# Values product with V stationary and turned output in both attentions, with raw rows turned at the entry of grouped attention

## The chip, the cores and the metric

The kernel runs on one core of one Trainium2 chip. The metric is the device time of one execution in microseconds. Matrix products run on TensorE, elementwise work on VectorE, ScalarE and GpSimd, and most transfers are issued by SyncE's queue. In rows of a profile they are PE (its weight loads PEld), DVE, ACT, POOL and SP or SPq.

## The reference

A trunk of two layers in fp32 on 768 rows of width 1024: a prompt of 256 rows and a sample of 512, which attend each within themselves. Layer 0 is multi-head latent attention (16 heads), layer 1 grouped-query attention (16 query heads, 8 key-value heads of 128); behind each stands a mixture of 16 experts. A final norm gives both outputs.

```python
def _block_attention(q, k, v, scale):              # for each block of 128 queries
    sc = jnp.einsum('bqkgd,bskd->bkgqs', qi, k) * scale
    p = jax.nn.softmax(sc, axis=-1).astype(v.dtype)
    return jnp.einsum('bkgqs,bskd->bqkgd', p, v)

def _gqa_axial(h, w_qkv, g_qn, g_kn, w_o, row, col):
    proj = h @ w_qkv                               # q | k | v
    q = _axial_rope(_rms(q, g_qn), row, col)
    k = _axial_rope(_rms(k, g_kn), row, col)
    return _block_attention(q, k, v, HD ** -0.5) @ w_o

for i in range(DEPTH):
    x = x + mixer_i(_rms(x, g_attn[i]))            # i = 0 latent, i = 1 grouped
    x = x + _ec_moe(_rms(x, g_ffn[i]), ...)
return _rms(x, g_final)
```

`_rms` divides a row by the root of its mean square and multiplies by the gain.

## The kernel before, in words

The program is a row of stages, one after the other: latent attention (A, tiles named a_), its output block (O0, names o_), the experts of layer 0 (names m_), grouped attention (B, names b_), its output block (O1, names o_ too), the experts of layer 1, the final norm. Rows go in six tiles of 128. Each engine has its own instruction list, written out in the code; semaphores join the lists, and nothing else orders them. fp32 operands of the large products are split in a high and a low part of a faster type (fp32r), and three products (high·high, low·high, high·low) are summed.

**Attention.** `Core` holds what both attentions share. A unit is one head with two query tiles and its keys: two key tiles in the prompt, four in the sample. A group is two heads, six units; there are eight groups, `loop_groups` runs the middle ones in a loop. For unit n: `pe_scores` (A) or `pe_scores_of_parts` (B) puts the scores in PSUM, `dve_max` finds maxima, `act_exp` the exponentials and their sums, `pe_turn` transposes them, `act_copy` and `dve_copy` each bring one query tile's half to SBUF, `pe_pv` multiplies with V, and `dve_out` multiplies the result by 1/sum (`dve_rinv`) on its way to an output buffer that is stored once a group (`store`). In the product the turned probabilities are stationary and V moves, one query tile after the other, so the result has queries on partitions. Between the turn and the product of a unit TensorE projects one tile of the next group (`project` in B, L1102). In B, after the third and fifth unit, ScalarE (`split_high`, L948) and VectorE (`split_low`, L1018) split half of the weights of the group after next.

**Entry of B.** `InputNorm` loads the rows of x; ScalarE sums squares, GpSimd makes 1/root, VectorE applies it and the gain (L155), TensorE turns the normed rows (L175), ScalarE copies (L138), VectorE makes the low part (L167). The first group's weights are loaded and split there too, and the rotary tables are made by GpSimd (L908, L913).

**Output blocks.** For tile i, `load_o` loads the attention's rows, TensorE turns them (`turn_o`, L1490), ScalarE and VectorE make high and low parts (`copy_oT`, `low_oT`, L1366), TensorE projects in four parts (`project`), VectorE adds the residual (`add`), norms (`normalise`, L1387), SyncE stores acc and xn (`store`), TensorE turns xn (`turn_x`, L1518), VectorE copies it (`copy_xT`, L1390), TensorE makes the router's logits (`route`, L1525). In O1 a row has 2048 elements and comes in two halves. On TensorE the turn of tile i+1's input and of tile i-1's xn stand inside tile i's projection, and `route(i-1)` before its last part.

The order of SyncE's list in an output block, on which the buffers depend:

```python
for i in range(TILES):
    if i + 2 < TILES:
        load_o(i + 2)
    ...
    store(i)
    if i + 2 < TILES:
        load_x(i + 2)
```

## Time and profile before

| what | us |
|---|---|
| median of 3 runs | 2410.26 |
| lowest and highest run | 2408.37, 2411.53 |
| span of the profiled execution | 2406.4 |
| TensorE busy in it | 2205.8 (92%) |
| VectorE, ScalarE, GpSimd busy | 1613.7, 1261.6, 545.4 |

The profile lists of the profiled execution its span, from the first to the last instruction; its whole time is not listed apart, so the runs' median stands for it. The stages lie in the span so: A 0 to 376, O0 to 496, experts to 1080, B to 1588, O1 to about 1796, experts to 2383, final norm to the end. A row of a timeline gives the start from the span's start, how long it lasted, engine, line, operation, operands as output<-inputs, shapes and count; in brackets how long the engine stood idle before it and what ended that. The granted clock is the share of TensorE's full speed in a stretch.

### The profile page before, as it was taken

The numbers are of one execution on the slowest core, as the hardware profiler recorded it, in microseconds if no ns is written. First come the engines' busy times: TensorE is split into PE (matmuls) and PEld (weight loads), VectorE is DVE, ScalarE is ACT, GpSimd is POOL, SyncE is SP. The second block draws the span as 40 slices with busy tenths as digits, with TensorE's granted clock in tenths as the row PEclk, the third lists the DMA queues.
The fourth block names the chain that finished last, engine by engine and source line by source line (L and its number), as shares of the span: only waits on it lengthen the run. The fifth ranks groups of instructions, "written<-read, shape, count | busy, mean of one in ns | idle before, by whom it ended". The sixth has DMA issues, their size and how long they took to land. (4 is left out here: it accounts for less than half of the span.)

```text
span 2406.4 us, 32340 instructions
## 1 busy us (share of the span) xinstructions
PE 2205.8 (92%) x11028; PEld 1677.9 (70%) x11028; DVE 1613.7 (67%) x1832; ACT 1261.6 (52%) x1486; POOL 545.4 (23%) x430
## 2 busy tenths in 40 slices
PE   8899998969999999977899999969969999999993
PEld 5677776747777777746788888757756777777772
DVE  3566664578888888855566566552258888888883
ACT  3444443157777777743443434341107777777772
POOL 1100000012234233205232222200000332344222
PEclk9999998979999999987999999989979999999997
DMA  7000004769999999934111112152169999999983
GB/s 264 1 14 8 13 14 156 280 228 378 385 385 378 396 382 383 351 95 135 36 49 49 49 48 61 56 191 88 70 245 342 382 381 389 390 380 383 393 295 126
DMA packets 169530, 520.40 MB, mean 216 GB/s; under 512 B 11808, under 2 KB 49440, under 8 KB 169184
## 3 DMA queue, kind: packets, MB, share of 16 engines
q1 hardware_dynamic: 162272, 494.05, 54.4%
q0 software_dynamic: 7168, 25.17, 4.5%
q8 instruction: 55, 0.90, 0.2%
q14 instruction: 35, 0.29, 0.0%
HBM read 481.43 MB, written 37.75 MB: 216 GB/s over the span
## 5 line engine op out<-in xcount | busy, mean ns | idle before, releaser
L1764 DVE TENSOR_TENSOR m_w_lo<-s_raw,m_w_hi 128x2048 fp32r<-128x2048 f32 x384 | 865.9, 2288 | 144.6 <-ACT m_w_hi L1713 143.0
L1713 ACT ACTIVATE m_w_hi<-s_raw 128x2048 fp32r<-128x2048 f32 x384 | 731.1, 1916 | 175.9 <-PE m_ps_down L1809 77.3
L1807 PE MATMUL m_ps_gate<-m_w_hi,m_xeT_hi 128*96 128x512 f32 x512 | 206.0, 402 | 3.8 <-DVE m_xeT_lo L1770 3.8
L1807 PE MATMUL m_ps_down<-m_w_hi,m_hidT_hi 128*96 128x512 f32 x512 | 203.9, 398 | 3.8 <-DVE m_hidT_lo L1770 3.8
L1809 PE MATMUL m_ps_gate<-m_w_hi,m_xeT_lo 128*96 128x512 f32 x512 | 204.3, 399 | 0.0
L1809 PE MATMUL m_ps_down<-m_w_hi,m_hidT_lo 128*96 128x512 f32 x512 | 204.1, 399 | 0.0
L1807 PE MATMUL m_ps_up<-m_w_hi,m_xeT_hi 128*96 128x512 f32 x512 | 203.9, 398 | 0.0
L1684 POOL DMA_INDIRECT acc<-m_ye,m_row_scatter x32 | 47.0, 1469 | 688.4 <-ACT m_ye L1730 688.4
L1809 PE MATMUL m_ps_up<-m_w_hi,m_xeT_lo 128*96 128x512 f32 x512 | 202.7, 396 | 0.0
L1808 PE MATMUL m_ps_gate<-m_w_lo,m_xeT_hi 128*96 128x512 f32 x512 | 202.5, 395 | 0.0
L1808 PE MATMUL m_ps_down<-m_w_lo,m_hidT_hi 128*96 128x512 f32 x512 | 202.3, 395 | 0.0
L1808 PE MATMUL m_ps_up<-m_w_lo,m_xeT_hi 128*96 128x512 f32 x512 | 200.8, 392 | 0.0
L1680 POOL COPY m_row_scatter<-s_row_of 96x1 uint32 (+1 forms) x32 | 181.8, 5681 | 46.2 <-DMA acc<-m_ye,m_row_scatter 46.2
L1114 PE MATMUL b_ps_projected<-b_w_hi,b_xnT 128*128 128x512 f32 x384 | 159.1, 414 | 2.5 <-DVE b_w_lo L1020 2.5
L1116 PE MATMUL b_ps_projected<-b_w_hi,b_xnT_lo 128*128 128x512 f32 x384 | 154.3, 402 | 0.0
L1115 PE MATMUL b_ps_projected<-b_w_lo,b_xnT 128*128 128x512 f32 x384 | 154.1, 401 | 0.0
L1511 PE MATMUL o_ps_y<-o_w_lo,o_oT_hi 128*128 128x512 f32 x288 | 115.2, 400 | 0.0
L961 ACT ACTIVATE s_raw<-b_ps_projected 128x384 f32<-128x384 f32 x48 | 23.5, 490 | 168.7 <-PE b_ps_projected L1116 168.7
L1807 PEld LDWEIGHTS m_ps_down<-m_w_hi,m_hidT_hi 128*96 128x96 f32 x512 | 83.5, 163 | 39.9 <-DVE m_hidT_lo L1770 4.1
L1807 PEld LDWEIGHTS m_ps_gate<-m_w_hi,m_xeT_hi 128*96 128x96 f32 x512 | 83.6, 163 | 38.0 <-DVE m_xeT_lo L1770 4.4
L1808 PEld LDWEIGHTS m_ps_down<-m_w_lo,m_hidT_hi 128*96 128x96 f32 x512 | 83.8, 164 | 36.7 <-issue 0.2
L921 POOL TENSOR_TENSOR s_raw<-s_raw,b_minus_half 128x3 f32<-128x3 f32 x48 | 41.1, 856 | 300.6 <-DVE s_raw L1030 300.5
(228 smaller groups left out, 4200.4 us busy)
## 6 DMA issues: line engine op xcount, KB each, us to landing
s_raw<-in_w_gate SPq DMA_DIRECT2D x128, 1024.0 KB, 7.6
s_raw<-in_w_up SPq DMA_DIRECT2D x128, 1024.0 KB, 7.3
s_raw<-in_w_down SPq DMA_DIRECT2D x128, 1024.0 KB, 7.8
s_raw<-in_w_qkv_b SPq DMA_DIRECT2D x16, 512.0 KB, 5.8
s_raw<-in_w_qkv_b SPq DMA_DIRECT2D x32, 256.0 KB, 6.1
s_raw<-in_w_o_b SPq DMA_DIRECT2D x1, 8192.0 KB, 23.2
acc<-o_x SPq DMA_DIRECT2D x12, 512.0 KB, 2.6
xn<-o_xn SPq DMA_DIRECT2D x12, 512.0 KB, 3.0
```

The costliest lines, as they stand in the source:

```text
L921: pool.tensor_tensor(rstd[:, t % 2, :], mean[:, t % 2, :], half[:, :], ALU.pow).then_inc(rstd_ready, 1)
L1114: pe.matmul(out, xnT[:, k, at], w_hi[:, slot, k, :], start=(k == 0), stop=False)
L1115: pe.matmul(out, xnT[:, k, at], w_lo[:, slot, k, :], start=False, stop=False)
L1116: last = pe.matmul(out, xnT_lo[:, k, at], w_hi[:, slot, k, :], start=False, stop=(k == KD - 1))
L1511: pe.matmul(y_ps[:, n, :], high, w_lo[:, k, cols], start=False, stop=False)
L1680: pool.tensor_copy(row_scatter[:, :], shared.row_of[:, bass.ds(e, 1)]).then_inc(scatter_rows_ready, 1)
L1684: pool.indirect_dma_start(out=io.acc, out_offset=bass.IndirectOffsetOnAxis(ap=row_scatter[:, :], axis=0), in_=ye[:, :], in_offset=None, co ...
L1713: act.activation(hi[:, split, :, :].rearrange("p k n -> p (k n)"), raw[:, slot, :], ACT.Copy).then_inc(hi_ready, 1)
L1764: dve.tensor_tensor(lo[:, split, :, :].rearrange("p k n -> p (k n)"), raw[:, slot, :], hi[:, split, :, :].rearrange("p k n -> p (k n)"), A ...
L1807: pe.matmul(out[:, cols], left_hi[:, k, :], hi[:, split, kk, cols], start=(k == 0), stop=False)
L1808: pe.matmul(out[:, cols], left_hi[:, k, :], lo[:, split, kk, cols], start=False, stop=False)
L1809: last = pe.matmul(out[:, cols], left_lo[:, k, :], hi[:, split, kk, cols], start=False, stop=(k == KD - 1))
```

## The change

Six things change.

1. `pe_pv` makes V stationary and moves the turned probabilities of both query tiles at once; the result has V's columns on partitions and 256 queries. In B both operands are split in high and low parts and three products are summed (`act_copy` copies all of the unit, then `dve_copy` subtracts; `values_low` makes V's low part).
2. The weighting by 1/sum is done on the probabilities before they are turned, by GpSimd (`pool_scale`), two products a unit. `dve_out` becomes one copy.
3. The output is stored per unit, through two buffers, into an o_a or o_b that is laid out turned.
4. The output blocks load it turned: `turn_o` goes, and `load_o(i + 2)` moves behind `store(i)` and waits for the product that used its buffer.
5. B's entry turns raw x. The norm's gain is multiplied into the weights when they are split, one fused step per 128 rows; 1/root is applied when a projection leaves PSUM. The first group's weights and the tables are loaded during the last expert of layer 0, and split at its end.
6. In B the load of the output weights stands behind the stores of the last group but one.

The core of the diff:

```diff
     def pe_turn(self, pe, n, unit, ident):
         for j in range(2):
-            pe.wait_ge(self.exp_done, 2 * n + j + 1)
-            wait(pe, self.out_done, 2 * n - 1 + j)
+            pe.wait_ge(self.scaled, 2 * n + j + 1)
+            if j == 1:
+                wait(pe, self.out_done, n)
...
+        pe.wait_ge(self.copied_act, n + 1)
+        pe.wait_ge(self.copied_dve, n + 1)
+        for k in range(nk):
...
+            pe.matmul(self.pv, v_of(key + k), self.probsT[:, :, k, :], start=first, stop=False)
+            pe.matmul(self.pv, v_of(key + k), self.probsT_lo[:, :, k, :], start=False, stop=False)
+            last = pe.matmul(self.pv, v_lo_of(key + k), self.probsT[:, :, k, :], start=False, stop=final)
...
+    def pool_scale(self, pool, n, unit):
+        for j in range(2):
+            probs = self.probs[:, unit % 2, j, 0:nk * P]
+            pool.wait_ge(self.rinv_done, 2 * n + j + 1)
+            pool.tensor_tensor(probs, probs, self.rinv[:, unit % 2, j:j + 1].to_broadcast([P, nk * P]),
+                               ALU.mult).then_inc(self.scaled, 1)
...
+    def dve_out(self, dve, g, n, unit, first):
+        dve.wait_ge(self.pv_done, n + 1)
+        if not (first and unit < 2):
+            dve.wait_ge(self.stored[unit % 2], 8 * (g * NU + unit - unit % 2))
+        dve.tensor_copy(self.out[:, unit % 2, :, :], self.pv).then_inc(self.out_done, 1)
...
@@ gqa_block, SyncE
-            sp.wait_ge(proj_done, NU * GROUPS)
-            sp.dma_start(shared.w_o_b, io.w_o_b[0].rearrange("(k p) n -> p k n", p=P)).then_inc(shared.w_o_landed, 16)
-            core.store(sp, GROUPS - 2, 0)
-            core.store(sp, GROUPS - 1, 1)
+                for unit in range(NU):
+                    core.store(sp, g * NU + unit, unit, slice(0, HD), bass.ds(g * 2 + UNITS[unit][1], 1))
+                if isinstance(g, int) and g == GROUPS - 2:
+                    sp.wait_ge(proj_done, NU * GROUPS)
+                    sp.dma_start(shared.w_o_b, io.w_o_b[0].rearrange("(k p) n -> p k n", p=P)
+                                 ).then_inc(shared.w_o_landed, 16)
...
@@ gqa_block, ScalarE and VectorE
+                for k in range(h * HALF_K, (h + 1) * HALF_K):
+                    last = act.activation(w_hi[:, slot, k, :], w_raw[:, slot, k, :], ACT.Copy, scale=g_in[:, k:k + 1])
...
+                for k in range(h * HALF_K, (h + 1) * HALF_K):
+                    last = dve.scalar_tensor_tensor(out=w_lo[:, slot, k, :], in0=w_raw[:, slot, k, :],
+                                                    scalar=g_in[:, k:k + 1], in1=w_hi[:, slot, k, :],
+                                                    op0=ALU.mult, op1=ALU.subtract)
...
@@ output_block
             def load_o(i):
-                for q in range(i * HALVES, (i + 1) * HALVES):
-                    wait(sp, oT_done, q - 1)
...
+                wait(sp, y_done, 2 * i - 2)
+                sp.dma_start(o_in[:, i % 2, :, :], o_dram[ORDER[i]]).then_inc(o_landed[i % 2], 16)
...
             for i in range(TILES):
-                if i + 2 < TILES:
-                    load_o(i + 2)
...
                 store(i)
                 if i + 2 < TILES:
+                    load_o(i + 2)
                     load_x(i + 2)
...
-                if i + 1 < TILES:
-                    turn_o(i + 1)
```

SyncE's list in O0, from the stores of the first tile to those of the second (acc and xn are the stores, o_o_in the attention's output, o_x the residual rows, s_raw the first experts' weights), before:

```order
L1251 DMA o_o_in<-o_a 128x1024 x2
L1266 DMA acc<-o_x 128x1024
L1268 DMA xn<-o_xn 128x1024
L1261 DMA o_x<-in_x_sample 128x1024
L1947 DMA s_raw<-in_w_gate 128x2x1024
L1947 DMA s_raw<-in_w_up 128x2x1024
L1251 DMA o_o_in<-o_a 128x1024
L1266 DMA acc<-o_x 128x1024
L1268 DMA xn<-o_xn 128x1024
```

and of the change:

```order
L1337 DMA o_o_in<-o_a 128x1024
L1351 DMA acc<-o_x 128x1024
L1353 DMA xn<-o_xn 128x1024
L1337 DMA o_o_in<-o_a 128x1024
L1346 DMA o_x<-in_x_sample 128x1024
L2034 DMA s_raw<-in_w_gate 128x2x1024
L2034 DMA s_raw<-in_w_up 128x2x1024
L1351 DMA acc<-o_x 128x1024
L1353 DMA xn<-o_xn 128x1024
```

Before, the loads of tiles 1 and 2 stand ahead of tile 0's stores; now only tile 1's does, and tile 2's stands right behind the xn store.

VectorE's list in a step of B that begins behind a weight split (b_w_lo or s_w_qkv_lo; L1041 and L1045, now L1125 and L1129, are the rotation), before:

```order
L1020 TENSOR_TENSOR b_w_lo<-s_raw,b_w_hi 128x2048
L292 COPY s_raw<-b_ps_probsT 128x512
L297 RECIPROCAL b_rinv<-b_rowsum 128x2
L1041 TENSOR_TENSOR s_raw<-b_normed,b_tables 128x6x32 x2
L1045 TENSOR_TENSOR b_normed<-s_raw 128x384
L1027 TENSOR_REDUCE s_raw<-s_raw 128x3
```

and of the change:

```order
L1090 SCALAR_TENSOR_TENSOR s_w_qkv_lo<-s_raw,s_g_attn_b,s_w_qkv_hi 128x512 x4
L330 TENSOR_TENSOR b_probsT_lo<-b_ps_probsT,b_probsT_hi 128x1024
L319 RECIPROCAL b_rinv<-b_rowsum 128x1 x2
L1125 TENSOR_TENSOR s_raw<-b_normed,b_tables 128x6x32 x2
L1129 TENSOR_TENSOR b_normed<-s_raw 128x384
L1111 TENSOR_REDUCE s_raw<-s_raw 128x3
```

The rotation keeps its place, behind a split in four parts and a subtraction of the whole unit in place of a copy of half of it.

SyncE's list at the end of B, before:

```order
L319 DMA o_b<-s_raw 128x6x256
L889 REGISTER_ALU
L889 COMPARE_AND_BRANCH
L894 DMA s_raw<-in_w_o_b 128x16x1024
L319 DMA o_b<-s_raw 128x6x256 x2
```

and of the change:

```order
L355 REGISTER_ALU
L355 COMPARE_AND_BRANCH
L346 DMA o_b<-s_raw 128x2x128 x6
L939 DMA s_raw<-in_w_o_b 128x16x1024
L346 DMA o_b<-s_raw 128x2x128 x6
```

The load of 8 MB stood ahead of the stores of the last two groups; it now stands between them, and the last group's six stores follow it.

## Rows read from the trace of the kernel before

**Rows 1.** Table by stages: length, busy us of PE, PEld, DVE, ACT, POOL, clock, DMA.

```profile
378.00:505.00 127.00, 97.47 (x496) 81.04 (x496) 67.42 (x120) 24.23 (x30) 6.24 (x16) 0.84 0.59 212
...
1077.00:1135.00 58.00, 37.23 (x152) 29.91 (x153) 27.30 (x27) 20.13 (x34) 30.35 (x37) 0.73 0.48 152
...
1565.00:1650.00 85.00, 64.50 (x331) 53.45 (x332) 40.29 (x53) 30.73 (x44) 0.85 (x3) 0.88 0.45 162
...
1650.00:1790.00 140.00, 126.78 (x609) 106.31 (x607) 43.53 (x70) 12.15 (x17) 3.70 (x10) 0.93 0.38 142
```

**Rows 2.** Timeline of TensorE in A: start, length, engine, line, operation, operands, [idle before].

```profile
346.12 1.08 PE L220 MATMUL a_ps_scores<-a_kT,a_qT 96*128 96x256 f32 x4
...
361.45 2.01 PE L253 MATMUL a_ps_probsT<-a_V,a_probsT_sb 128*128 128x64 f32 x16 [0.34 <-ACT a_probsT_sb L273]
```

**Rows 3.** Two lines of GpSimd in B: durations in ns, first and last start.

```profile
L924 POOL TENSOR_TENSOR b_normed<-s_raw x48: 827/829/1683, 1120.0 to 1557.1; 128x384 f32<-128x384 f32 x48
...
L908 POOL TENSOR_TENSOR b_tables<-s_raw x3: 1836/1838/3528, 1096.1 to 1108.6; 128x768 f32<-128x768 f32 x3
```

**Rows 4.** Timeline of one tile of O0, all engines

```profile
401.14 1.28 DVE L1387 SCALAR_TENSOR_TENSOR o_xn<-o_x,o_rstd,o_gain 128x1024 f32<-128x1024 f32 x1 [2.27 <-POOL o_rstd L1313]
...
402.46 0.33 SPq L1268 DMA_DIRECT2D xn<-o_xn  x1
...
403.53 1.04 PE L1495 MATMUL o_ps_oT<-s_ident,o_o_in 128*128 128x128 f32 x8
...
404.60 1.03 ACT L1325 ACTIVATE o_oT_hi<-o_ps_oT 128x1024 fp32r<-128x1024 f32 x1 [4.54 <-PE o_ps_oT L1495]
...
405.66 1.23 DVE L1366 TENSOR_TENSOR o_oT_lo<-o_ps_oT,o_oT_hi 128x1024 fp32r<-128x1024 f32 x1 [3.23 <-ACT o_oT_hi L1325]
...
408.16 1.93 PE L1533 MATMUL o_ps_router_a<-o_w_router,o_xnT 128*128 128x16 f32 x16
```

**Rows 5.** Transfers issued in O0: operation, count, KB each, median us to landing

```profile
o_x<-in_x_sample SPq DMA_DIRECT2D x4, 512.0 KB, 4.7
```

**Rows 6.** The buffer o_in, all its loads

```profile
DMA to landing us min/median/max: 3.5/4.0/10.8
```

**Rows 7.** Timeline at the entry of B

```profile
1083.13 1.06 ACT L129 ACTIVATE s_raw<-s_raw 128x1024 f32<-128x1024 f32 x1 [12.94 <-DMA s_raw<-acc]
...
1095.73 0.76 PE L1114 MATMUL b_ps_projected<-b_w_hi,b_xnT 128*128 128x512 f32 x1 [0.92 <-DVE b_w_lo L1020]
```

**Rows 8.** Timeline of TensorE in a step of B's loop

```profile
1316.31 1.95 PE L253 MATMUL b_ps_probsT<-b_V,s_raw 128*128 128x128 f32 x16
...
1318.02 0.37 PE L233 MATMUL b_ps_scores<-b_qkT_hi 128*128 128x256 f32 x1
...
1318.22 0.28 PE L234 MATMUL b_ps_scores<-b_qkT_lo,b_qkT_hi 128*128 128x256 f32 x1
...
1318.34 0.28 PE L235 MATMUL b_ps_scores<-b_qkT_hi,b_qkT_lo 128*128 128x256 f32 x1
...
1325.27 0.49 PE L1127 MATMUL b_ps_projected<-s_ident,b_normed 128*128 128x128 f32 x3
```

**Rows 9.** Timeline of VectorE in the same step

```profile
1320.71 2.28 DVE L1020 TENSOR_TENSOR b_w_lo<-s_raw,b_w_hi 128x2048 fp32r<-128x2048 f32 x1
...
1324.21 0.56 DVE L1045 TENSOR_TENSOR b_normed<-s_raw 128x384 f32<-128x384 f32 x1
```

**Rows 10.** Timeline of SyncE's queue in B's tail

```profile
1557.12 26.97 SPq L319 DMA_DIRECT2D o_b<-s_raw  x2
```

**Rows 11.** Tensor o_b, all its stores and loads

```profile
DMA to landing us min/median/max: 3.5/4.0/22.5
```

**Rows 12.** Timeline of VectorE in O1, the second addition of three tiles

```profile
1722.33 0.69 DVE L1375 TENSOR_TENSOR o_x<-o_x,o_ps_y 128x512 f32<-128x512 f32 x1 [2.04 <-PE o_ps_y L1512]
...
1753.19 0.69 DVE L1375 TENSOR_TENSOR o_x<-o_x,o_ps_y 128x512 f32<-128x512 f32 x1 [2.04 <-PE o_ps_y L1512]
...
1778.64 0.69 DVE L1375 TENSOR_TENSOR o_x<-o_x,o_ps_y 128x512 f32<-128x512 f32 x1 [2.04 <-PE o_ps_y L1512]
```

More of the change, by code:

```diff
@@ L286, in dve_max, with dve_rinv @@
                           ALU.mult).then_inc(self.negmax_done, 1)
+    def dve_rinv(self, dve, n, unit):
+        wait(dve, self.scaled, 2 * n - 2)
+        for j in range(2):
+            dve.wait_ge(self.exp_done, 2 * n + j + 1)
+            dve.reciprocal(self.rinv[:, unit % 2, j:j + 1], self.rowsum[:, unit % 2, j:j + 1]).then_inc(self.rinv_done, 1)
     def dve_copy(self, dve, n, unit):
@@ new lines, in dve_out, with store @@
+    def dve_out(self, dve, g, n, unit, first):
[3 more added lines that the diff above has]
+        dve.tensor_copy(self.out[:, unit % 2, :, :], self.pv).then_inc(self.out_done, 1)
+    def store(self, sp, n, unit, rows, place):
+        tile, _ = UNITS[unit]
+        sp.wait_ge(self.out_done, n + 1)
+        sp.dma_start(self.o_dram[tile:tile + 2, rows, place, :].rearrange("t p k n -> p (t k) n"),
+                     self.out[:, unit % 2, :, :]).then_inc(self.stored[unit % 2], 16)
@@ L475, in _, with step @@
                     pool.wait_ge(w_ukv_landed, 16)
-                    stage(0)
+                    stage_keys(0)
+                    stage_queries(0, 0)
+                    stage_queries(0, 1)
                 c_scale(t)
-            stage(1)
-            with pool.Fori(2, GROUPS) as g:
-                stage(g)
+            stage_keys(1)
+            stage_queries(1, 0)
+            stage_queries(1, 1)
+            core.pool_scale(pool, 0, 0)
+            def step(g, slot, first, last):
+                for unit in range(NU):
+                    if not (last and unit == NU - 1):
+                        core.pool_scale(pool, g * NU + unit + 1, (unit + 1) % NU)
+                    if isinstance(g, int) and g >= GROUPS - 2:
+                        continue
+                    if unit == 2:
+                        stage_keys(g + 2)
+                    if unit in (3, 4):
+                        stage_queries(g + 2, unit - 3)
+            loop_groups(pool, step)
         @block.scalar
@@ L669, in step @@
                     core.dve_copy(dve, n, unit)
-                    core.dve_rinv(dve, n, unit)
+                    if not (last and unit == NU - 1):
+                        core.dve_rinv(dve, n + 1, (unit + 1) % NU)
                     if not last:
                         piece(g + 1, 1 - slot, unit)
-                    core.dve_out(dve, g, n, unit, slot, first or (isinstance(g, int) and g < 2))
+                    core.dve_out(dve, g, n, unit, first)
                     if not (last and unit >= NU - 2):
@@ L936, in _, with step @@
                 table(h)
-                norm.pool_tile(pool, 2 + h, half[:, 0:1])
-            norm.pool_tile(pool, TILES - 1, half[:, 0:1])
+                x_scale(h)
             pool.wait_ge(tables_ready, 5 * 3)
             for t in range(TILES):
+                if t + 3 < TILES:
+                    x_scale(t + 3)
                 tile(t, t)
-            with pool.Fori(1, GROUPS) as g:
-                for t in range(TILES):
-                    tile(g * NU + t, t)
+            core.pool_scale(pool, 0, 0)
+            def step(g, slot, first, last):
+                for unit in range(NU):
+                    if not (last and unit == NU - 1):
+                        core.pool_scale(pool, g * NU + unit + 1, (unit + 1) % NU)
+                    if not last:
+                        tile(g * NU + NU + unit, unit)
+            loop_groups(pool, step)
         @block.scalar
@@ L1080, in step @@
                     core.dve_copy(dve, n, unit)
-                    core.dve_rinv(dve, n, unit)
+                    if not (last and unit == NU - 1):
+                        core.dve_rinv(dve, n + 1, (unit + 1) % NU)
                     if unit == 0:
@@ L1104, in project @@
                 if isinstance(g, int) and g == 0:
[L1105 to L1107 removed]
+                    pe.wait_ge(x_split, t + 1)
+                    wait(pe, v_split, m - 1)
                 else:
@@ L1117, in project, with turn_x @@
                 last.then_inc(proj_done, 1)
+            def turn_x(t):
+                pe.wait_ge(x_landed[t % 4], 16 * (t // 4 + 1))
+                wait(pe, x_split, t - 1)
+                for k in range(KD):
+                    last = pe.transpose(x_turns[:, t % 2, k // 4, k % 4, :], x[:, t % 4, k * P:(k + 1) * P],
+                                        shared.ident[:, :])
+                last.then_inc(x_turned, 1)
             def turn(g, t, banks):
```

366 lines of the change are left out of this document (203 added, 163 removed).

## Prediction

> **What bounds the kernel now.** I read the table by stages first. The mixtures of experts keep TensorE busy nearly all the time, and the change leaves their arithmetic alone. TensorE waits in four stretches: the first output block (97.5 us busy of 127, granted clock 0.84 of full speed), the entry of grouped attention (37.2 of 58, 0.73), that attention's tail (64.5 of 85) and the second output block (126.8 of 140) [rows 1]. Then I read the timelines of these stretches, looking for what ends each wait of TensorE. In the two attentions' loops TensorE is nearly full: there only its own passes, or a producer that comes too late, count. In the output blocks and at the seams it is a chain of transfer, ScalarE and VectorE. Latent attention is A below, grouped attention B, their output blocks O0 and O1.
>
> The rows come from one execution with a span of 2406.4 us; the runs' median is 2410.26, so 3.9 us lie around the span. I carry these over and add the sum of the differences to the median.
>
> **A: +5 us (0 to +12).** The passes cost the same. Before, 16 passes of 64 columns for a unit of four key tiles show 2.01 us; four of 256 fp32 columns, as in the scores, show 1.08 [rows 2], so eight about 2.0. The weighting by 1/sum moves from VectorE's scaling of the output to two GpSimd products ahead of the turn. Width 512 is not shown; 829 ns for 384 and 1838 for 768 [rows 3] put one between 1.1 and 1.2 us, a pair at 2.4. In the loop a unit's exponentials end a step (over 5 us) ahead of its turn, and GpSimd does little else: hidden. In the last group no projection hides anything, and the product waits for both copies of the turned probabilities, VectorE's coming behind its maxima. Today the wait is 0.34 for ScalarE's alone [rows 2]. I put 0.7 more on each of six units, and 0.8 on the loop's start. Zero if VectorE's copy is in time; 12 if each of the last units waits for most of a pair.
>
> **O0: +14 us (+7 to +27).** The turns of the attention's output go, 1.04 us a tile with its tail beside the next turns [rows 4]: 0.9 won. But on SyncE's queue the load of tile i+2 moves from ahead of tile i's stores to behind them, and ahead of the x load and the weights. Follow a tile: the xn store is issued from 402.46 to 402.8 [rows 4], then the load. The x load issued at that spot takes 4.7 to land [rows 5]: 407.5. ScalarE's copy, 1.03: 408.5. VectorE's subtraction, 1.23: 409.8 [rows 4]. Queued behind it on VectorE is the copy of the turned x, of the same width, 1.2: 411.0. The router's passes wait for that copy; they began at 408.16 [rows 4] and could now begin at 407.3. So 3.7 lost and 0.9 won, +2.8 on each of tiles 2 to 5: 11.2. With the fastest landing of this buffer, 3.5, a tile loses 1.6; with the slowest, 10.8 [rows 6], 8.9. I take 4.7, since it is the same size from the same spot. The stage's clock of 0.84 shows that pauses are paid for twice: 1 us more a tile; less 1.2 for the first tile, whose turns go too. Sum +14.
>
> **Entry of B: -10 us (-14 to -4).** Before, x is there at 1083.1, when ScalarE squares it, and the first projection starts at 1095.73 [rows 7]: norm, turn, copy, subtraction and the weights' split lie between. After, raw x is turned when it lands, and the first weights are split in the last expert. With the lengths of the same forms, eight turns at 1.04, or twice that at half the clock, copy 1.03, subtraction 1.23 [rows 4], it starts at 1087.6: 8.1 earlier. Five more tiles without VectorE's norm give some 2. The splits lie beside the last expert's passes, in pauses of ScalarE and VectorE; the qkv weights and tables (3 MB) replace 4 MB of expert weights that are no longer read there. If that cover fails they cost some 4 us, hence the upper end with the second gain gone.
>
> **B's loop: -3 us (-12 to +6).** A wide unit holds TensorE from 1316.31 to 1318.02, 1.71 us; after, 12 passes of 256 columns at the 0.12 between 1318.22 and 1318.34 [rows 8]: 1.40. That is -0.31, half of it for a narrow unit, -1.5 a group, -10.8 over seven. Against it stands VectorE. The weight split, 2.28 us in one piece [rows 9], becomes four fused steps. A fused step of 1024 shows 1.28 [rows 4]; four of 512 I put at 0.69 each, 2.76, with its overhead. Ahead of the rotation also comes a subtraction of 1024 (1.23) where a copy of 512 was, and the subtraction for V. The rotation, which ended at 1324.8 [rows 9] for turns at 1325.27 [rows 8], is then 1.0 to 1.3 later: 0.7 too late, in the 12 steps with a split: +8. At the lower end VectorE's slack covers it; at the upper one all 42 steps lose some 0.4. GpSimd's pair has over 2 us of slack here by the estimate above.
>
> **B's tail: +14 us (+5 to +20).** Six units without projections: ScalarE copies all 1024 elements, and only then VectorE subtracts, so each unit's chain grows by about 1.5, less what the maxima hide: +7. Then the stores: each unit stores alone into two buffers, so unit 2's copy-out waits for unit 0's store, and that stands behind the 8 MB load of the output weights, which is issued at the same moment as before and whose queue the last group's stores now join. Today the two stores issued from 1557.12 on [rows 10] meet the same load, and the slowest transfer took 22.5 us instead of 4.0 [rows 11]: landing at 1579.6. Unit 2 wants to copy out at about 1573: +7. The lower end is the chain at 5 and no stall.
>
> The Trainium skill ("DMA: Bandwidth & Descriptors", Queues, rings and completion order) says that each DMA engine consumes its descriptors in ring order. That is the stall just told; the 22.5 agrees.
>
> **O1: -28 us (-33 to -20).** Here TensorE turns sixteen blocks a tile in two halves, and waits for VectorE between them. Tiles are 30.9 apart (1722.33 to 1753.19); the last, with nothing left to turn, takes 25.45 [rows 12]. Without turns all should come to some 25.2: -5.7 on three tiles, -4.5 on each of two, -2 at the start. The load that moved behind the stores has time here: lengths as in O0, copy and subtraction doubled, put the turned x about 16 us after the additions, and the router's passes stand 17.8 after them. At the upper end that slack is missed by 2 on four tiles.
>
> **Sum:** 5 + 14 - 10 - 3 + 14 - 28 = -8, so 2402 us.
>
> **Rivals.**
> *GpSimd becomes the bound (slower).* Each unit's turn waits for two products there. For it: the same kind went from 829 to 1683 ns, and from 1838 to 3528 [rows 3], in single cases. Against it: the medians are the low values. It decides from about 1.8 us a product, when exponentials, reciprocals and pair fill a step of A. At 2.6 it adds 1.6 us to some 32 units, less -8 elsewhere: 2402 + 45 = 2447 us. Chance 0.09.
> The Trainium skill ("GPSIMD Engine Reference", 8. Key points) says GpSimd shares its SBUF interfaces with VectorE and contends with instructions of two SBUF inputs. The high values of the rows fit it; by this rule the products beside B's weight splits alone would double, some 24 in all.
>
> *The gain is eaten.* O0's loads land in 8 instead of 4.7 beside the experts' weights (the slowest takes 10.8 [rows 6]), so O0 is +27, or every rotation in B is late, the loop at +6. Either gives 2411 to 2415, both 2424. Chance 0.25.
>
> *The moved loads do no harm.* If the stores pass the weight load and O0's loads land in 3.5, tail +5 and O0 +7: 2386 us; with a loop that keeps its gain, 2380. For it: half the transfers of o_b land within 4.0 [rows 11]. Chance 0.15.
>
> **Chances.** The forecast has 0.51, its own range 2394 to 2410. A difference within 0.2% (2405.4 to 2415.1) can't be told from none. Of the forecast 0.37 lies below that and 0.14 within, of the eaten gain 0.12 within and 0.13 above, GpSimd's 0.09 above, the harmless case's 0.15 below. Faster 0.52, same 0.26, slower 0.22. The range takes in both neighbours and stops short of GpSimd's case: 2382 to 2424.
>
> **What would show it.** In the new profile: TensorE waiting 3 to 4 us on four tiles of O0 for VectorE's copy of the turned x, behind a late load; O1's tiles 25 us apart; B's first projection 4 to 5 us after x lands; a wait for the rotation in each step with a weight split; one of about 7 us in B's last group, ended by a store; GpSimd's products near 1.2 us. Products above 1.8 in A's loop would make the forecast wrong at once; no wait in O0 or none in B's tail would put it too high.

## The result, and the profile after

The changed kernel takes 2432.77 us (median of 4 runs, 2431.86 to 2437.43) against 2410.52 for the kernel before, a ratio of 1.0102 with a 95% interval of 1.0089 to 1.0114. The forecast was 2402.0 with a range of 2382 to 2424: the sign was wrong, and the time lies outside the range.

The span of the profiled execution is 2431.1 us, 24.7 more than before. The table below cuts both spans at the same events (a stage's first and last pass on TensorE, or the addition that ends a tile) and sets each term of the forecast beside what it measured; the cuts come from the timelines of TensorE and VectorE.

| term | forecast | measured | from the cuts (before, after) |
|---|---|---|---|
| A | +5 | +13.3 | start +1.7; loop 243.4, 249.9; last group 24.6, 29.7 |
| O0 | +14 | +22.0 | seam 12.35, 10.69; six tiles 87.5, 111.1 |
| entry of B | -10 | -9.4 | to the first projection 26.7, 18.3; to the first turn -1.0 |
| B's loop | -3 | +9.6 | 404.7, 414.3 |
| B's tail | +14 | +22.5 | last group 26.2, 48.7 |
| O1 | -28 | -32.4 | seam 18.2, 12.9; tiles 177.1, 150.0 |
| both stages of experts | 0 | -1.2 | 563.5, 562.9; 562.0, 561.4 |
| sum | -8 | +24.4 | |

The two terms that were to save time came out as forecast or better. All four terms that were to cost, or to gain a little, came out 8 to 13 us too low. Of A's start, 1.2 lie between the first scores and the first turn (3.5 before, 4.6 after); the rest is not clear of chance, since with the same code there the start ends between 103.7 and 106.4 in the runs below.

The table by stages after, with the columns of [rows 1]: A's last group, the steady tiles of O0, eight us before and nine us behind one wait in it, and B's last group.

```profile
355.00:385.00 30.00, 22.58 (x99) 12.39 (x97) 13.24 (x32) 9.97 (x26) 9.34 (x10) 1.00 0.06 14
...
408.00:471.00 63.00, 51.92 (x219) 42.71 (x218) 15.07 (x15) 6.62 (x9) 2.25 (x6) 0.84 0.53 200
...
430.00:438.00 8.00, 8.00 (x41) 6.60 (x40) 1.78 (x2) 1.15 (x2) 0.76 (x2) 1.00 0.56 193
...
443.00:452.00 9.00, 9.00 (x33) 7.68 (x33) 1.38 (x2) 0.65 (x1) 0.00 (x0) 0.62 0.18 72
...
1592.00:1641.00 49.00, 28.36 (x129) 23.75 (x127) 19.09 (x38) 12.16 (x27) 11.76 (x13) 0.76 0.49 188
```

The eighth column is the granted clock. TensorE never rests in the third and fourth rows, and yet the clock is full in one and 0.62 in the other: what lies between them is the wait for the router. In the kernel before, the same tiles had no wait and the full clock:

```profile
398.00:457.00 59.00, 59.00 (x321) 49.69 (x320) 21.27 (x26) 8.96 (x13) 2.97 (x8) 1.00 0.74 276
```

**O0: the wait as forecast, the clock behind it three times as dear.** One tile of the timeline after, from the xn store to the end of the passes at half clock (start, length, engine, line, operation; in brackets the idle time before it and what ended it):

```profile
429.81 0.69 DVE L1455 TENSOR_TENSOR o_x<-o_x,o_ps_y 128x512 f32<-128x512 f32 x1 [1.80 <-PE o_ps_y L1584]
...
434.02 0.34 SPq L1353 DMA_DIRECT2D xn<-o_xn  x1
...
434.40 0.43 SPq L1337 DMA_DIRECT2D o_o_in<-o_a  x1
...
439.09 1.06 ACT L1408 ACTIVATE o_oT_hi<-o_o_in 128x1024 fp32r<-128x1024 f32 x1 [7.41 <-DMA o_o_in<-o_a]
...
440.18 1.23 DVE L1446 TENSOR_TENSOR o_oT_lo<-o_o_in,o_oT_hi 128x1024 fp32r<-128x1024 f32 x1 [6.18 <-ACT o_oT_hi L1408]
441.32 1.22 DVE L1473 COPY o_xnT<-o_ps_xT 128x1024 f32<-128x1024 f32 x1
442.59 2.98 PE L1605 MATMUL o_ps_router_a<-o_w_router,o_xnT 128*128 128x16 f32 x16 [3.61 <-DVE o_xnT L1473]
...
445.99 0.63 PE L1583 MATMUL o_ps_y<-o_w_lo,o_oT_hi 128*128 128x512 f32 x1
...
446.42 0.63 PE L1584 MATMUL o_ps_y<-o_w_hi_own,o_oT_lo 128*128 128x512 f32 x1
...
450.20 0.39 PE L1584 MATMUL o_ps_y<-o_w_hi_own,o_oT_lo 128*128 128x512 f32 x1
...
450.43 0.40 PE L1582 MATMUL o_ps_y<-o_w_hi_own,o_oT_hi 128*128 128x512 f32 x1
450.63 0.69 DVE L1455 TENSOR_TENSOR o_x<-o_x,o_ps_y 128x512 f32<-128x512 f32 x1 [1.51 <-PE o_ps_y L1584]
```

Every link of the forecast chain is there: the load lands 4.7 after its issue (434.4 to 439.1), the copy, the subtraction and the copy of the turned x follow, and TensorE waits 3.61. The four such waits are 3.4 to 4.3 long and come to 15.4. Then read the starts. Behind the wait the router's passes take 2.98 where 1.93 stood before [rows 4], and passes of 512 columns stand 0.43 apart until 449.8, then 0.23. TensorE ran at 1.2 GHz for some seven us and then at 2.4 again. The tiles are 20.8 apart (429.81 to 450.63; the others 20.6 to 21.3) where they were 14.76.

The Trainium skill ("TensorE: Matmul & The Clock Gate", HAM oscillation — how this bites in real kernels) describes this pattern: a wait for a transfer ahead of each tile, and every tile's start at the lower clock. The trace agrees, on four tiles in a row.

**A: eight wide passes are dearer than sixteen narrow ones.** A unit's product and the scores behind it in a step of the loop, before and then after:

```profile
222.19 1.89 PE L253 MATMUL a_ps_probsT<-a_V,a_probsT_sb 128*128 128x64 f32 x16
223.92 0.65 PE L220 MATMUL a_ps_scores<-a_kT,a_qT 96*128 96x512 f32 x1
```

```profile
233.44 1.94 PE L260 MATMUL a_ps_probsT<-a_probsT_sb,a_V 128*64 128x256 f32 x8
235.31 1.13 PE L222 MATMUL a_ps_scores<-a_kT,a_qT 96*128 96x512 f32 x2
```

From start to start it is 1.73 before and 1.87 after. A narrow unit shows 0.83 and 1.01. Four wide and two narrow units make 0.92 a group; the loop's groups are 0.93 longer on average (243.4 to 249.9 over seven). That the two agree is in part chance: from turn to turn a wide unit without a wait takes 6.75 (230.38 to 237.13) where it took 6.47 (225.69 to 232.16), twice the difference of the product alone, and the turn's waits for the output's copy fell from 5.3 over the loop to 1.6.

**B's loop.** TensorE's waits in the seven groups (engine and line, what ended the wait, total, times, longest), after (1177 to 1592) and then before (1153 to 1557):

```profile
PE b_ps_projected L1216 <- DVE b_normed L1129: 11.1, 16, 1.2
PE b_ps_scores L235 <- DVE b_qkT_lo L1138: 10.0, 7, 1.5
```

```profile
PE b_ps_scores L233 <- DVE b_qkT_lo L1054: 6.8, 7, 1.1
```

The rotation is late in 16 steps by 0.69 on average, where 12 steps by 0.7 were forecast. The gain that was to outweigh it is too small. A wide product after, a narrow one after and a narrow one before, each with the pass behind it:

```profile
1580.47 0.36 PE L262 MATMUL b_ps_probsT<-b_probsT_hi,b_V 128*128 128x256 f32 x1
...
1581.95 0.28 PE L235 MATMUL b_ps_scores<-b_qkT_hi 128*128 128x256 f32 x1
```

```profile
1316.41 0.36 PE L262 MATMUL b_ps_probsT<-b_probsT_hi,b_V 128*128 128x256 f32 x1
...
1317.20 0.39 PE L235 MATMUL b_ps_scores<-b_qkT_hi 128*128 128x512 f32 x1
```

```profile
1344.46 1.06 PE L253 MATMUL b_ps_probsT<-b_V,s_raw 128*128 128x128 f32 x8
1345.27 0.48 PE L233 MATMUL b_ps_scores<-b_qkT_hi 128*128 128x512 f32 x1
```

A wide product takes 1.48 where it took 1.71, 0.23 less instead of 0.31, and a narrow one 0.79 where it took 0.81, 0.02 less instead of 0.15.

**B's tail.** The stores and the first copy-out that waits for one, and then TensorE's waits for the low part between 1590 and 1642:

```profile
1593.04 0.47 SPq L939 DMA_DIRECT2D s_raw<-in_w_o_b  x1
1599.61 41.96 SPq L346 DMA_DIRECT2D o_b<-s_raw  x6
...
1617.80 0.42 DVE L338 COPY s_raw<-b_ps_probsT 128x256 f32<-128x256 f32 x1 [8.42 <-DMA o_b<-s_raw]
```

```profile
PE b_ps_probsT L262 <- DVE b_probsT_lo L330: 12.2, 5, 2.6
```

The stall behind the 8 MB load is there, 8.4 long. Beside it five units pause 1.8 to 2.6 for the copy and the subtraction, and the clock is 0.76 in the stretch; before, it was full in the last group.

**O1 and the entry.** The second addition of two tiles, as in [rows 12]: 24.96 apart, where 25.2 was forecast. And B's entry, where raw x is turned when it lands and the first projection follows 4.3 later (12.6 before, [rows 7]).

```profile
1728.29 0.69 DVE L1455 TENSOR_TENSOR o_x<-o_x,o_ps_y 128x512 f32<-128x512 f32 x1 [2.02 <-PE o_ps_y L1584]
...
1753.25 0.69 DVE L1455 TENSOR_TENSOR o_x<-o_x,o_ps_y 128x512 f32<-128x512 f32 x1 [2.01 <-PE o_ps_y L1584]
```

```profile
1117.66 3.67 PE L1204 MATMUL b_ps_scores<-s_ident,s_raw 128*128 128x128 f32 x16 [13.96 <-DMA s_raw<-acc]
...
1122.00 0.79 PE L1195 MATMUL b_ps_projected<-s_w_qkv_hi,b_xnT 128*128 128x512 f32 x1 [0.67 <-DVE b_xnT_lo L1098]
```

**GpSimd** has a product of 512 at 1.04 us (durations in ns, least, median, longest; the 96 include 32 of 256, which take 613), where 1.1 to 1.2 was the estimate. One wait of TensorE in A's loop ends with it, 2.75 at its start, and none later.

```profile
L298 POOL TENSOR_TENSOR a_probs<-a_probs,a_rinv x96: 613/1040/1042, 104.7 to 380.4; 128x512 f32<-128x512 f32 x64, 128x256 f32<-128x256 f32 x32
```

### The profile page after: what moved, and what is told of

Its sections match the earlier page's. It is cut to its first block and busy times, and to the rows that moved or that the text cites. A ratio compares the mean times of both kernels' runs of the same rounds, so it can differ in the third digit from the quotient of the medians.

```text
span 2431.1 us, 31528 instructions
## 1 busy us (share of the span) xinstructions
PE 2199.3 (90%) x10404; PEld 1618.0 (67%) x10404; DVE 1693.7 (70%) x1916; ACT 1299.2 (53%) x1528; POOL 723.7 (30%) x622
## 5 line engine op out<-in xcount | busy, mean ns | idle before, releaser
L1195 PE MATMUL b_ps_projected<-s_w_qkv_hi,b_xnT 128*128 128x512 f32 x384 | 157.9, 411 | 3.2 <-DVE b_xnT_lo L1098 1.9
L1197 PE MATMUL b_ps_projected<-s_w_qkv_hi,b_xnT_lo 128*128 128x512 f32 x384 | 153.8, 400 | 0.0
L1196 PE MATMUL b_ps_projected<-s_w_qkv_lo,b_xnT 128*128 128x512 f32 x384 | 153.4, 400 | 0.0
L298 POOL TENSOR_TENSOR a_probs<-a_probs,a_rinv 128x512 f32<-128x512 f32 (+1 forms) x96 | 84.2, 898 | 181.6 <-DVE a_rinv L319 181.6
L298 POOL TENSOR_TENSOR s_raw<-s_raw,b_rinv 128x512 f32<-128x512 f32 (+1 forms) x96 | 98.1, 1042 | 131.2 <-DVE b_rinv L319 131.2
L1034 ACT ACTIVATE s_raw<-b_ps_projected,s_raw 128x384 f32<-128x384 f32 x48 | 27.9, 582 | 164.5 <-PE b_ps_projected L1197 164.5
```

The costliest lines, as they stand in the source:

```text
L298: pool.tensor_tensor(probs, probs, self.rinv[:, unit % 2, j:j + 1].to_broadcast([P, nk * P]), ALU.mult).then_inc(self.scaled, 1)
L1195: pe.matmul(out, xnT[:, k, at], w_hi[:, slot, k, :], start=(k == 0), stop=False)
L1196: pe.matmul(out, xnT[:, k, at], w_lo[:, slot, k, :], start=False, stop=False)
L1197: last = pe.matmul(out, xnT_lo[:, k, at], w_hi[:, slot, k, :], start=False, stop=(k == KD - 1))
```

## The experiments

Each is an edit of the changed kernel unless it says otherwise. Ratios are to the kernel before on the same chip, which took 2409.8, 2407.48 and 2410.1 us in the three series (first four, next four, last two).

### O0: the load ahead of the stores

```diff
             for i in range(TILES):
+                if i + 2 < TILES:
+                    load_o(i + 2)
...
                 store(i)
                 if i + 2 < TILES:
-                    load_o(i + 2)
                     load_x(i + 2)
```

> The changed kernel (2432.8 us) with one line moved: in both output blocks the load of the attention's output for tile i+2 stands ahead of the stores of tile i again, and goes out as soon as tile i's product is done, which is 4 us before the xn store. My theory: the load behind the xn store is the whole of O0's loss. Then the 3.6 us wait of TensorE before the router's passes goes on four tiles, and with it the 7 us at half clock behind each wait; tiles in O0 go from 20.8 to about 14 apart, 27 us in all: 2406. Rival 1, the transfers beside the first experts' weights are slow wherever they are issued: the wait shrinks by at most 1 to 2 us a tile, 2422 to 2428. Rival 2, the clock falls in O0 for another reason: the wait goes but the half clock stays, 2418. O1 stays at 25 us a tile by every theory.

Measured: 2400.75 us, ratio 0.9961 (0.9949 to 0.9974), 32 below the changed kernel. O0's tiles are 13.76 apart, and the stage takes 82.1 instead of 111.1. The edit moves the load in O1 too, which takes 149.6 instead of 150.0; 1.7 more are won between O0's last addition and B.

```profile
407.00:462.00 55.00, 55.00 (x290) 46.42 (x289) 21.48 (x27) 9.11 (x13) 2.99 (x8) 1.00 0.83 305
```

No wait is left and the clock is full. So the place of one load in SyncE's list cost all that O0 lost, and also hid 5.4 us that the missing turns give (87.5 before to 82.1). This one edit turns the change from a loss into a gain.

### O0: the wait filled with idle passes

Here the load stays where the change put it. TensorE does 32 transposes that nothing uses, into a spare bank, before it waits for the router's operand of tiles 0 to 3 in O0.

```diff
                 project(i, 2)
+                if layer == 0 and 1 <= i <= 4:
+                    for k in range(32):
+                        pe.transpose(spare_ps[:, k % 4, :], ident, ident)
                 if i:
                     route(i - 1)
```

> The changed kernel with 32 transposes of the identity into an otherwise unused PSUM bank on TensorE ahead of the router's passes, in O0 on the four tiles that wait there. They add some 3.3 us of work to a wait of 3.6. If the half clock behind each wait (about 0.43 us a pass instead of 0.23, for 7 us) comes from the pause, tiles drop from 20.8 to about 17.5 apart, 11 to 13 us in all: 2421. If the low clock has another cause, nothing is won: 2432 to 2435.

Measured: 2419.95 us, ratio 1.0043 (1.0026 to 1.006). Two additions, one tile apart:

```profile
424.73 0.69 DVE L1456 TENSOR_TENSOR o_x<-o_x,o_ps_y 128x512 f32<-128x512 f32 x1 [0.63 <-PE o_ps_y L1585]
...
442.44 0.69 DVE L1456 TENSOR_TENSOR o_x<-o_x,o_ps_y 128x512 f32<-128x512 f32 x1 [0.63 <-PE o_ps_y L1585]
```

The operand comes as late as before, but the tile takes 17.7 instead of 20.8. This splits the loss: 13.76 for the work alone (the experiment before), 3.9 for the wait, and 3.1 for the clock behind it (3.0 to 3.5 in three of the four tiles). The next tile shows where the filling failed: its router waited 0.91 behind the idle passes, and the clock was 0.66 soon after (the tile ends at 462.43, 20 later).

```profile
456.01 1.96 PE L1606 MATMUL o_ps_router_a<-o_w_router,o_xnT 128*128 128x16 f32 x16 [0.91 <-DVE o_xnT L1474]
```

```profile
458.00:463.00 5.00, 5.00 (x16) 3.96 (x16) 1.25 (x2) 0.00 (x0) 0.00 (x0) 0.66 0.01 2
```

### B's tail: the 8 MB load from another queue

```diff
@@ SyncE, in the last group but one
-                    sp.wait_ge(proj_done, NU * GROUPS)
-                    sp.dma_start(shared.w_o_b, ...)
@@ ScalarE, after its last step of that group
+                        act.wait_ge(proj_done, NU * GROUPS)
+                        act.dma_start(shared.w_o_b, ...)
```

> The changed kernel with the 8 MB load of grouped attention's output weights issued by ScalarE's queue, at the same point (last projection done), in place of SyncE's. Theory: the last group's stores wait behind it in SyncE's queue, so the 8.4 us for which VectorE waits for a store, and the slow clock behind it, go: last group from 48.7 to about 37 us, 2421. Rival, the transfer engines are simply full for 23 us and any store waits whatever its queue: the wait stays over 5 us, 2429 to 2433.

Measured: 2425.67 us, ratio 1.0062 (1.0043 to 1.0081); the last group takes 41.6 instead of 48.7. The wait for a store is gone. What is left in the group on TensorE:

```profile
PE b_ps_probsT L262 <- DVE b_probsT_lo L330: 12.2, 5, 2.6
...
PE b_ps_projected L1216 <- DVE b_normed L1129: 3.8, 1, 3.8
```

The stores of o_b that were issued while the 8 MB were on their way, here (1592 to 1615) and then in the changed kernel (1598 to 1606):

```profile
DMA to landing us min/median/max: 4.0/7.6/8.5
```

```profile
DMA to landing us min/median/max: 13.1/15.6/18.1
```

So the stall is worth 7.1, as the forecast had it (+7). The load slows the stores from the other queue too, but they land in time. The rest of the group's loss is 15.4: that half of the term was put at 7. Of it 10.7 are the pauses for the low part (12.2, where the product waited 1.5 before) and 1.3 a later rotation of the last tile (3.8, before 2.5); the other 3.4 go with a clock of 0.84 where before had the full one. The expected 37 was missed for that reason.

### B's loop: the rotation first

```diff
                     n = g * NU + unit
-                    core.dve_copy(dve, n, unit)
-                    ... (dve_rinv)
                     if unit == 0: rotate(g * NU + TILES - 1, TILES - 1)
                     elif not last: rotate(g * NU + NU + unit - 1, unit - 1)
+                    core.dve_copy(dve, n, unit)
+                    ... (dve_rinv)
```

> The changed kernel with the rotary step ahead of the subtraction of the turned probabilities and of the reciprocals in VectorE's list in B. Theory: of the loop's loss against its forecast, the wait of TensorE for the rotation (9.6 us in 14 waits between 1240 and 1535, two a group) is one part, and VectorE's order is its cause. The subtraction has 5 us to spare there, so the wait goes and nothing comes for it: a group from 58.9 to about 57.5, 9 us in all: 2424. Rival, VectorE as a whole is too full behind a split and the wait moves to the product or to the scaled probabilities: 2430 to 2435.

Measured: 2421.47 us, ratio 1.0049 (1.0032 to 1.0066). The loop takes 404.8 instead of 414.3. TensorE's waits in it, 1177 to 1581:

```profile
PE b_ps_scores L235 <- DVE b_qkT_lo L1138: 10.0, 7, 1.5
PE b_ps_probsT L249 <- DVE s_raw L338: 2.9, 14, 0.2
```

The wait for the rotation is gone, and 9.5 us with it: this was the whole loss of the loop. But the loop then stands at the 404.7 of before, where products shorter by 0.23 in four units a group and by 0.02 in two should give 0.96 x 7 = 6.7. Two other waits for VectorE take that back: the one for b_qkT_lo is 3.2 longer over the loop (10.0, before 6.8), and the turn waits 2.9 for the output's copy, where it did not before.

### The three together

The edits of the first, third and fourth experiment in one kernel.

> The changed kernel with three edits at once: the output blocks' load ahead of the stores, the output weights of B on ScalarE's queue, the rotation first in VectorE's list in B. If they act in three separate stretches they add: 2432.8 - 32 - 7 - 11 = 2382, 1.2% faster than the kernel before. Rival: they share a cause (what one frees the other had already been waiting behind), 2388 or more.

Measured: 2381.38 us, ratio 0.989 (0.9869 to 0.991). O0 takes 82.3, B's loop 404.9, the last group 37.4: the total is the expected sum, but not place by place. The last group took 41.6 with the load alone and 48.4 with the rotation alone, and both together win 4.2 more than the load. Its five pauses are the same 12.2 and the wait for the rotation falls only from 3.8 to 2.6; the clock is 0.92 in it, where it was 0.84 with the load alone (the first row; the second has all three edits):

```profile
1592.00:1634.00 42.00, 25.26 (x130) 21.30 (x129) 19.31 (x39) 12.16 (x27) 11.97 (x13) 0.84 0.55 217
```

```profile
1553.00:1591.00 38.00, 22.38 (x132) 18.72 (x130) 19.37 (x39) 12.16 (x27) 12.19 (x13) 0.92 0.62 241
```

### The last groups: scores ahead of the product

In the last group of A and of B nothing is projected. This kernel, built on the one before, has TensorE make the scores of unit n+2 ahead of the product of unit n there, beside the pause.

```diff
+                    if last and unit < NU - 2:
+                        scores(g, slot, unit + 2)
                     core.pe_pv(pe, n, unit, ...)
-                    if unit < NU - 2:
+                    if unit < NU - 2 and not last:
                         scores(g, slot, unit + 2)
```

(In B from the group's second unit on.)

> As the run with three edits, and in the last group of both attentions TensorE makes the scores of unit n+2 ahead of unit n's product instead of behind it (in B from the second unit on). Theory: in the last groups TensorE pauses about 1.3 us (A) and 2.6 us (B) in each unit while ScalarE copies and VectorE subtracts, and in B the pause also halves its clock; 1.8 us (A) and 1.4 us (B) of scores fill it. A's last group 29.7 to about 25 us, B's 41.6 to about 34: 12 us in all. Rival: GpSimd's pair of products (2.04 us) ends each unit's chain, so the next turn waits for it: the pause moves and at most 4 us are won.

Measured: 2375.91 us, ratio 0.9871 (0.985 to 0.9891), 5.5 less instead of 12. A's last group went from 29.7 to 25.9, B's from 37.4 to 35.5. In B a wait for the low part remains, 1.6 on average:

```profile
PE b_ps_probsT L262 <- DVE b_probsT_lo L330: 8.0, 5, 2.6
```

The 41.6 that the expectation started from in B was the group with the load alone; 4.2 of the expected 12 had been won by the three edits together. The scores also fill less of the pause in B than was assumed. What makes the pause is ScalarE's copy and VectorE's subtraction one after the other, which the last experiment shortens.

### A's product in split operands

Built on the kernel before: A's product as in B, three fast passes instead of one fp32 pass.

```diff
-                    core.pe_pv(pe, n, unit, lambda t: V[:, slot, t, head * DV:(head + 1) * DV])
+                    core.pe_pv(pe, n, unit, lambda t: V[:, slot, t, head * DV:(head + 1) * DV],
+                               lambda t: V_lo[:, slot, t, head * DV:(head + 1) * DV])
...
+                    dve.tensor_tensor(V_lo[:, slot, 0:PROMPT_TILES, :]..., bank[:, PROMPT:], at, ALU.subtract)
```

> As the run before it in this list, with latent attention's product in split operands too (12 passes of 256 columns in the faster type for a wide unit in place of 8 in fp32; ScalarE copies the whole unit, VectorE subtracts it and V). Theory: A's loop lost 0.97 us a group because 8 fp32 passes of 256 columns take 1.87 us where 16 of 64 took 1.73, and nothing else changed there; at the 0.12 a pass that B shows a wide unit takes 1.5, a group goes from 35.7 to about 33.9, 13 us over the loop, less some 3 for the longer copies in the last group: 10 us less than the run before. Rival: VectorE, with 1.22 us more or less in each unit, comes too late, and A's loop stays or grows.

Measured: 2393.71 us, ratio 0.9945 (0.9924 to 0.9967), 17.8 more instead of 10 less. A wait of A's loop, 230 to 350:

```profile
PE a_ps_probsT L262 <- DVE a_probsT_lo L330: 8.0, 11, 1.6
```

The rival theory held. TensorE's passes are shorter (a wide product 1.41, 246.56 to 247.97), but half the products wait for VectorE's subtraction, and a steady group takes 37.0 where it took 35.7. The same form costs little in B's loop, where a projection of some 6 us lies between turn and product; in A it is 1.6 to 2.3. The last group, with the longer copies, takes 30.3 instead of 25.9.

### GpSimd's products twice in A

```diff
             pool.wait_ge(self.rinv_done, 2 * n + j + 1)
+            if self.probsT_lo is None:
+                wait(pool, self.scaled, 2 * n + j)
+                pool.tensor_tensor(self.spare[:, 0:nk * P], probs, self.rinv[...], ALU.mult)
             pool.tensor_tensor(probs, probs, self.rinv[...], ALU.mult).then_inc(self.scaled, 1)
```

> The changed kernel with GpSimd's work per unit in A doubled: each product by 1/sum is done once more into a spare buffer, ahead of the real one, so a unit's pair takes 4 us instead of 2. Theory: in A's loop GpSimd is hidden behind the projections, with 2 to 3 us to spare, so the loop's group stays at 35.7 within 0.3 and only the last group pays some 2 us a unit: 2440 to 2447. The rival of the prediction (GpSimd is the bound in the loops): a group grows by about 2 us in each of six units, 80 us in all, 2510.

Measured: 2457.89 us, ratio 1.021 (1.0189 to 1.023), 25 more than the changed kernel, between the two expectations. A's loop takes 268.6 instead of 249.9, its last group 34.8 instead of 29.7.

```profile
PE a_ps_probsT L249 <- POOL a_probs L302: 7.2, 10, 1.2
```

With a pair of products twice as long (2.1 us more a wide unit) TensorE waits for GpSimd in some units, and a steady group grows by 2.4 instead of the 12 of a full chain. So the products are hidden in A's loop of the changed kernel, but some units have only about 0.9 to spare (2.1 less a wait of 1.2). The rival of the forecast was wrong on the price of a product and close on where it would decide.

### A's product with V moving

The change as it stands, but A's product issued as before, 16 passes of 64 columns, into a place of the turned probabilities that the next turn overwrites before anything reads it.

```diff
+        if v_lo_of is None:
+            for j in range(2):
+                for k in range(nk):
+                    last = pe.matmul(self.T[:, 0, j, 0:self.dv], self.probsT[:, j, k, :], v_of(key + k), ...)
...
+            return
```

> The changed kernel with latent attention's product issued as before it, V moving in 16 passes of 64 columns for a wide unit; the result goes to a place in PSUM that nobody reads, so the output of latent attention is left out of what is computed. All waits, copies and GpSimd's work stay. Theory: A's loop lost 0.97 us a group by its passes alone, so the group returns from 35.7 to 34.8 within 0.2, 6 to 8 us in all: 2425. Rival: the new order of waits costs it (GpSimd's weighting, the copies), and the loop stays at 35.7: 2431 to 2434. The last group's pauses are not touched by either.

Measured: 2430.26 us, ratio 1.0088 (1.0074 to 1.0102). A's loop takes 244.0, 5.9 less than with V stationary and 0.7 from before's 243.4: the loop's loss in A is the form of the product. The last group took 35.6 instead of 29.7, so A as a whole won nothing; the 2.4 by which the total fell lie in other stages, above all between B's first projection and its first turn (52.4 instead of 55.7), and no run shows why.

```profile
349.00:386.00 37.00, 28.97 (x138) 21.80 (x136) 13.69 (x32) 9.92 (x26) 9.34 (x10) 0.76 0.04 11
```

```profile
366.63 2.28 PE L260 MATMUL a_ps_probsT<-a_V,a_probsT_sb 128*128 128x64 f32 x16 [1.34 <-DVE a_probsT_sb L331]
368.69 3.73 PE L222 MATMUL a_ps_scores<-a_kT,a_qT 96*128 96x512 f32 x4
```

The pause ahead of the product is 1.34, as in the changed kernel (six pauses there of 0.87 to 1.51, here of 0.88 to 1.51), but here the clock fell, and four passes of the scores take 3.73 instead of 1.98. With the clock full in this group in one kernel and 0.76 in the other, with nearly the same pauses, a pause alone does not tell whether the clock falls.

### B's last group by halves

Built on the kernel with the scores early: in B's last group ScalarE copies one query tile's half, and VectorE subtracts it while ScalarE copies the other.

```diff
+        elif self.by_half(n):
+            act.wait_ge(self.turned, 2 * n + 1)
+            act.activation(self.probsT[:, 0, 0:nk, :], self.T[:, 0, 0:nk, :], ACT.Copy).then_inc(self.half_act, 1)
+            act.wait_ge(self.turned, 2 * n + 2)
+            act.activation(self.probsT[:, 1, 0:nk, :], self.T[:, 1, 0:nk, :], ACT.Copy).then_inc(self.copied_act, 1)
...
```

> As the run with the scores early, and in B's last group ScalarE copies and VectorE subtracts the turned probabilities of one query tile while the other's is turned and copied. Theory: the rest of the loss in B's tail is the chain turn, copy of 1024 (1.02 us), subtraction of 1024 (1.23) in a row, TensorE waiting 1.2 to 2.6 us for it in each unit; by halves the chain is 0.8 to 0.9 shorter, 5 units: 4 us, 2372. Rival: GpSimd's pair or the stores end the units: within 1 us of the run it starts from.

Measured: 2372.04 us, ratio 0.9844 (0.983 to 0.9857). The group takes 32.2 instead of 35.5, and the wait for the low part falls from 8.0 to 4.7:

```profile
PE b_ps_probsT L263 <- DVE b_probsT_lo L343: 4.7, 5, 1.9
```

This is the lowest median: 1.6% below the kernel before, 61 us below the change as it came. The intervals of the last two versions overlap (0.983 to 0.9857 and 0.985 to 0.9891), so the last step is shown by its group more than by the total. All of its five edits move instructions or split one; none touches what the change computes.

## Why the prediction was wrong

The waits that the forecast named all came, and no rival decided alone. The sum failed because three costs were too small and one gain too large, all on the same side.

- **The step that failed most, B's loop (-3 forecast, +9.6 measured): "-0.31, half of it for a narrow unit, -1.5 a group, -10.8 over seven".** The +8 for the late rotation was near (9.5, by moving it), though it came in 16 steps and not in 12. The gain it was set against was not there: 0.23 a wide product and 0.02 a narrow one make 6.7 over the loop, and two other waits for VectorE took 6.1 of them, so the loop with the rotation in time stands where it stood before. The spacing of 0.12 was read correctly [rows 8], but the first pass of a row of them takes 0.20 there already (1318.02 to 1318.22), and the narrow unit was taken as half of the wide one without a row. And a faster TensorE meets VectorE's results earlier than they come.
- **"The passes cost the same" (A, +5 and +13.3).** The 2.01 of [rows 2] was the product of the last group behind a wait, and it was compared by its length with an estimate of 2.0. In the loop the old form lasts 1.89 and the new 1.94, but from start to start they take 1.73 and 1.87, and seven groups at 0.93 make 6.5. The experiment with V moving gave 5.9 of it back. The last group (+5.1) was near its 4.2.
- **"The stage's clock of 0.84 shows that pauses are paid for twice: 1 us more a tile" (O0, +14 and +22.0).** The chain came out link by link, 3.4 to 4.3 of wait a tile. The stage's 0.84 says nothing of a pause in a tile: from 398 to 472 the kernel before had the full clock, and 0.75 and 0.52 at the stage's ends (378 to 398 and 472 to 505). Seven us at 1.2 GHz do the work of three and a half, and the clock term is 3.0 to 3.5 a tile, shown by the filled wait; 2 more on four tiles is 8 to 9 us.
- **"So each unit's chain grows by about 1.5, less what the maxima hide: +7" (B's tail, +14 and +22.5).** The stall was right: 7.1 against +7 when the load went to another queue. The rest was 15.4. The pauses for the low part are 12.2, some 2.4 in each of five units since nothing hides the copy, and the forecast had no term for the clock, which fell to 0.84 there even without the stall.
- **Entry of B (-10 and -9.4) and O1 (-28 and -32.4)** were near, their steps too: the tiles of O1 at 24.96, the first projection 4.3 after x lands. The seam ahead of O1 won 5.3, where 2 was put.

The rival *GpSimd becomes the bound* is out: 1.04 us a product, and one wait for it in A's loop. In B the products of 512 take 1.17 on average and 1.41 at most, not the double that the prediction worked out for those beside the weight splits. Its sum was wrong as well: 1.6 in 32 units is 51, not 45, and the harmless case with the loop's gain kept comes to 2378, not 2380. Neither decides anything. *The gain is eaten* named O0 and the rotations, as it happened, and at "both 2424" it is the nearest case. Its O0 was to come from slower loads, though; these landed in about the 4.7 that was taken. *The moved loads do no harm* is out: both harms are there.

What the range missed is that the terms were not independent. In O0 and in B's last group a chain made TensorE pause, and the clock made passes behind it dearer; A's last group paused at the full clock. One mis-sized step was at work in two terms, and the range took them as separate.

## What to carry to other kernels

Before a load is moved behind a store on a queue, follow its result to the first engine that waits, and price the wait together with the time at half clock behind it, here 3.9 and 3.1 us. Price a change of passes by the start-to-start distance in the loop where no wait stands, for the old form as for the new. And a gain on TensorE in a loop where another engine is nearly as full is worth only that engine's slack: move the late step of that engine first, then count.

## What the runs showed of the hardware

- Waits of 3.4 to 4.3 us on TensorE were followed by about seven us at 1.2 GHz, four times in a row. Passes that nobody uses, in the place of the wait, gave 3.0 to 3.5 us back in three of the four tiles.
- Pauses of 1.34 us went with the full clock in A's last group of one kernel and with a clock of 0.76 in another that differs in the shape of the passes; a wait of 0.91 behind idle passes was followed by 0.66; the same five pauses of 1.8 to 2.6 in B's last group went with 0.84 in one kernel and 0.92 in another. The runs do not show which property decides it.
- Sixteen fp32 passes of 64 columns took 1.73 us, eight of 256 took 1.87: four times the columns a pass at 2.2 times the distance.
- Stores of 128 KB landed in 4.0 to 8.5 us while 8 MB went through another engine's queue, against 13.1 and 18.1 behind it in the same queue and 1.8 without it. The Trainium skill ("DMA: Bandwidth & Descriptors", Queues, rings and completion order) says that SyncE's and ScalarE's queues are rings of their own, between which a DMA engine takes turns; the landing times agree: the stores no longer wait for the whole load, but land later than beside none.
